# Delta rule: the triangular inversion in skewed steps with gate chunks between them, and heads turned inside the output product

### What is the reference?

```python
def chunk_gated_delta_rule(q, k, v, g, beta):
    ...
    L = jnp.where(strict, jnp.einsum('bhnid,bhnjd->bhnij', k_beta, k) * decay, 0.0)
    A = jnp.eye(C, dtype=L.dtype) + L
    rhs = jnp.concatenate([v_beta, k_beta * jnp.exp(g)[..., None]], axis=-1)
    sol = lax.linalg.triangular_solve(A, rhs, left_side=True, lower=True)
    ...

def gdn_mixer(h, w_in, conv_w, a_log, dt_bias, norm_g, w_out):
    ...
    qkv, gate, b_raw, a_raw = jnp.split(proj, ...)
    qkv = jax.nn.silu(causal_depthwise_conv(qkv, conv_w))
    ...
    o = chunk_gated_delta_rule(q, k, v, g, beta)
    o = rmsnorm(o, norm_g) * jax.nn.silu(gate.reshape(B, S, GDN_HEADS, GDN_DV).astype(f32))
    return o.reshape(B, S, GDN_V).astype(h.dtype) @ w_out
```

### What was edited?

Each level's quarter becomes a step. Step t does the first product of its own quarter and the second product of step t - 2. ScalarE takes the first product out of PSUM, negated and unmasked; VectorE writes the second product into the inverse where a mask is set, with a predicated copy. Eight of the sixteen gate chunks (gate blocks 0 and 1) stand between the steps, with their results in two other buffers; the other eight stand one or two at a time between the state products. Two heads are turned ahead of the output product and each other head inside it.

```diff
-        gdn_after = [("score", 6), ("score", 7), ("invert", 0), ("conv", last), ("invert", 1), ("conv", last + 1), ("evac", 0),
-                     ("after_conv", last), ("invert", 2), ("after_conv", last + 1), ("conv", last + 2), ("invert", 3), ("conv", last + 3),
-                     ("after_conv", last + 2), ("invert", 4), ("after_conv", last + 3), *[("invert", n) for n in range(5, LEVELS)]]
+        gdn_after = [("score", 6), ("score", 7), ("invert", 0), ("conv", last), ("gate", (0, 0)), ("conv", last + 1), ("evac", 0),
+                     ("gate", (0, 1)), ("after_conv", last), ("gate", (0, 2)), ("after_conv", last + 1), ("conv", last + 2),
+                     ("step", 0), ("step", 1), ("step", 2), ("conv", last + 3), ("gate", (0, 3)), ("step", 3), ("after_conv", last + 2),
+                     ("step", 4), ("step", 5), ("after_conv", last + 3), ("gate", (1, 0)), ("step", 6), ("step", 7), ("step", 8),
+                     ("gate", (1, 1)), ("step", 9), ("step", 10), ("step", 11), ("gate", (1, 2)), ("step", 12), ("step", 13),
+                     ("step", 14), ("gate", (1, 3)), *[("step", n) for n in range(15, GDN_STEPS + 2)]]
...
 TensorE:
+                def step_of(t):
+                    m = t - 2
+                    if m >= 0:
+                        n, q = gdn_step(m)
+                        pe.wait_ge(S["gdn_y_ready"], m + 1)
+                        if n >= 2:
+                            pe.wait_ge(S["gdn_inv_turned"], 4 * (min(n, 5) - 2) + q + 1)
                         for name in gdn_products_of(n):
                             lhs, rhs = ("inv_t", "y") if name == "inv" else ("y", "inv_t")
                             see["tp_free"].wait(pe, back=1)
                             see["tp_ready"].up(four(bank(tp, see["tp_ready"].n % 2), lhs, rhs, q))
                             see["tp_free"].n += 1
-                        unit[q] = see["tp_ready"].n - 1
+                        unit[m] = see["tp_ready"].n - 1
+                    if t < GDN_STEPS:
+                        n, q = gdn_step(t)
+                        if n > 1:
+                            turned(unit[t - 4])
+                        else:
+                            pe.wait_ge(S["gdn_pairs_ready"], q + 1)
+                        if t >= 2:
+                            pe.wait_ge(S["gdn_y_ready"], t - 1)
+                        see["gdn_ly_ready"].up(four(bank(mx, t % 2), "lt", "inv", q))
...
-                product(gate_g, 3, norm_t)
+                gate_chunk((3, 2))
+                gate_chunk((3, 3))
                 u0 = see["tp_ready"].n
-                for h in range(GDN_H):
+                def turn_head(h):
                     pe.wait_ge(S["gdn_o_normed"], h + 1)
                     turn_tokens(gate, GDN_V, 2 * h)
-                finish(out_g, inner_t, need=last_of(u0))
+                def need_head(k):
+                    if 2 <= k // 2 + 1 < GDN_H:
+                        turn_head(k // 2 + 1)
+                    turned(u0 + k // 2)
+                turn_head(0)
+                turn_head(1)
+                finish(out_g, inner_t, need=need_head)
...
 ScalarE:
+                def step_of(t):
+                    ...
+                        see["gdn_y_ready"].up(act.activation(gdn_t["y"][:, q * BANK:(q + 1) * BANK], bank(mx, t % 2), ACT.Copy, scale=-1.0))
...
 VectorE:
-                    for q in range(4):
-                        see["gdn_ly_ready"].take(dve)
-                        see["gdn_y_ready"].up(dve.tensor_tensor(heads(part("y", q)), heads(bank(mx, q % 2)), mask, ALU.mult))
-                    for q in range(4):
-                        for name in gdn_products_of(n):
-                            see["tp_ready"].take(dve)
-                            see["tp_free"].up(dve.tensor_tensor(part(name, q), part(name, q), bank(tp, unit()), ALU.subtract))
-                        if 2 << n <= SQUARE:
-                            see["tp_free"].wait(dve)
-                            see["gdn_inv_turned"].up(dve.transpose(part("inv_t", q), part("inv", q)))
+                def step_of(t):
+                    if t < 2:
+                        return
+                    n, q = gdn_step(t - 2)
+                    for name in gdn_products_of(n):
+                        see["tp_ready"].take(dve)
+                        mask = four_of((3 + n) * P if name == "inv" else (3 + LEVELS + n - 5) * P)
+                        see["tp_free"].up(dve.copy_predicated(heads(part(name, q)), mask.bitcast(U32), heads(bank(tp, unit()))))
+                    if 2 << n <= SQUARE:
+                        see["tp_free"].wait(dve)
+                        see["gdn_inv_turned"].up(dve.transpose(part("inv_t", q), part("inv", q)))
...
+                gated(0)
+                gated(1)
+                for h in range(GDN_H):
+                    if h + 2 < GDN_H:
+                        gated(h + 2)
+                    if h >= 2:
+                        feed.to(out_g.chunk0 + HEAD + h - 1)
                     lo_part(inner_t, 2 * h, lambda k: ROWS["gdn_o"] + k % 2)
```

More of the change, by code:

```diff
@@ L32 @@
 LEVELS = 7
+GDN_STEPS = 4 * (LEVELS - 1)
 DIFF_H, DIFF_DH = 8, 64
@@ L68, in shape_constants @@
     after = (p[:, None] > p[None, :]).astype(np.float32)
-    gdn = np.concatenate([upto, after, np.ones((P, P), np.float32), pairs[:, :, 1].reshape(P, -1)], axis=1)
+    gdn = np.concatenate([upto, after, np.ones((P, P), np.float32), pairs[:, :, 1].reshape(P, -1), pairs[:, 5:, 0].reshape(P, -1)],
+                         axis=1)
     rel = np.arange(2 * SEQ - 1)
@@ L432, in build @@
         gdn_t["state"] = gdn_t["o1"] = gdn_t["inv"]
-        gdn_t["k0"] = gdn_t["conv"]
+        gdn_t["k0"] = gdn_t["gate"][:, 0:GDN_H * P]
         gdn_t["sq"] = gdn_t["y"][:, 0:2 * BANK]
@@ L452, in build, with gdn_step, gdn_early_gate @@
         last = 2 * qkv_blocks - 4
-        gdn_after = [("score", 6), ("score", 7), ("invert", 0), ("conv", last), ("invert", 1), ("conv", last + 1), ("evac", 0),
-                     ("after_conv", last), ("invert", 2), ("after_conv", last + 1), ("conv", last + 2), ("invert", 3), ("conv", last + 3),
-                     ("after_conv", last + 2), ("invert", 4), ("after_conv", last + 3), *[("invert", n) for n in range(5, LEVELS)]]
+        gdn_after = [("score", 6), ("score", 7), ("invert", 0), ("conv", last), ("gate", (0, 0)), ("conv", last + 1), ("evac", 0),
[4 more added lines that the diff above has]
+                     ("step", 14), ("gate", (1, 3)), *[("step", n) for n in range(15, GDN_STEPS + 2)]]
+        def gdn_step(n):
+            return 1 + n // 4, n % 4
+        def gdn_early_gate(i):
+            return gdn_t[("block", "conv")[i]]
         def gdn_products_of(n):
@@ L735, in wait_bank, with product @@
                     wait_evacuated(pe, g, i, part, back=2)
-            def product(g, i, xt, part=0, k0=0, need=None, between=None, step=1):
-                wait_bank(g, i, part)
+            def product(g, i, xt, part=0, k0=0, need=None, between=None, only=None):
+                if only in (None, 0):
+                    wait_bank(g, i, part)
                 kt, w = g.parts[part][0:2]
                 for p, (n, k, nk, _) in enumerate(g.chunks):
-                    if n != part:
+                    if n != part or only not in (None, p):
                         continue
@@ L1073, in gdn, with four, invert @@
                 unit = {}
[L1075 to L1087, removed]
-                    for q in range(4):
[L1089 to L1095, removed]
-                    for q in range(4):
-                        see["gdn_y_ready"].take(pe)
+                def four(dst, lhs, rhs, q):
+                    for c in range(4):
+                        cols = slice(q * BANK + c * P, q * BANK + (c + 1) * P)
+                        last = pe.matmul(dst[:, c * P:(c + 1) * P], gdn_t[lhs][:, cols], gdn_t[rhs][:, cols], start=True, stop=True)
+                    return last
+                def invert(_):
+                    pe.wait_ge(S["gdn_s_taken"], 8)
+                def step_of(t):
[5 more added lines that the diff above has]
+                            pe.wait_ge(S["gdn_inv_turned"], 4 * (min(n, 5) - 2) + q + 1)
                         for name in gdn_products_of(n):
@@ L1102, in invert, with gate_chunk @@
                             see["tp_free"].n += 1
-                        unit[q] = see["tp_ready"].n - 1
+                        unit[m] = see["tp_ready"].n - 1
[8 more added lines that the diff above has]
+                        see["gdn_ly_ready"].up(four(bank(mx, t % 2), "lt", "inv", q))
+                def gate_chunk(at):
+                    product(gate_g, at[0], norm_t, only=at[1])
                 blocks = qkv_g.times
-                steps = dict(conv=conv, after_conv=after_conv, decay=decay, reach=reach, score=score, invert=invert, evac=lambda n: None)
+                steps = dict(conv=conv, after_conv=after_conv, decay=decay, reach=reach, score=score, invert=invert, step=step_of,
```

(120 more changed lines are left out.)

### What does the profiler show before the change?

The page is one execution under the profiler, slowest core; times in us unless marked ns, Lnnn a source line. Parts: engine busy times, 40 slices in busy tenths (PEclk is TensorE's granted clock), DMA queues, the critical chain, the costliest instruction groups (busy, mean ns, idle before and its releaser), DMA issues.

```text
span 2104.0 us, 26766 instructions
## 1 busy us (share of the span) xinstructions
PE 1975.8 (94%) x9568; PEld 1657.9 (79%) x9568; DVE 1263.7 (60%) x1670; ACT 971.9 (46%) x1418; POOL 106.2 (5%) x124
## 2 busy tenths in 40 slices
PE   9999977999999999699999999976989999989998
PEld 7887766888878888588888887866878888878886
DVE  5554587655545558755555464878555556665554
ACT  5444434544455454754444544641264543334454
POOL 1000043000000000000000000010000001200000
PEclk9999898999999999899999998988999999999999
DMA  7655331555676655056565554530135453426463
GB/s 224 189 182 180 90 110 41 167 182 178 197 241 202 187 173 190 11 170 189 171 199 190 170 166 144 160 95 1 41 120 172 144 168 110 125 83 209 155 185 120
DMA packets 215924, 317.22 MB, mean 151 GB/s; under 512 B 16642, under 2 KB 115192, under 8 KB 215568
## 3 DMA queue, kind: packets, MB, share of 16 engines
q1 hardware_dynamic: 212704, 306.76, 46.7%
q0 software_dynamic: 3056, 9.07, 1.3%
q10 hardware_dynamic: 64, 0.02, 0.0%
HBM read 314.74 MB, written 3.16 MB: 151 GB/s over the span
## 4 chain that ended last, share of the span: by engine, by line
PE 85%; DVE 8%; ACT 3%; issue 2%; DMA 0%; POOL 0%; SPq 0%; DVEq 0%; ACTq 0%; POOLq 0%
PE acc L754 49%; PE acc L759 25%; PE tp L715 4%; PE tp L843 1%; PE mx L1084 1%; PE tp L1084 1%; DVE arena L2168 1%; PE mx L924 1%; ACT arena L1300 1%; DVE w_lo L1753 1%; DVE arena L1965 1%; PE mx L1124 1%; PE tp L1124 1%; DVE arena L2249 1%; PE mx L1195 0%
## 5 line engine op out<-in xcount | busy, mean ns | idle before, releaser
L1753 DVE TENSOR_TENSOR w_lo<-w_raw,w_hi 128x1024 fp32r<-128x1024 f32 (+1 forms) x589 | 715.2, 1221 | 540.7 <-ACT w_hi L1274 538.6
L1274 ACT ACTIVATE w_hi<-w_raw 128x1024 fp32r<-128x1024 f32 (+1 forms) x589 | 613.8, 1048 | 696.2 <-PE acc L759 675.9
L754 PE MATMUL acc<-w_hi,norm_hi 128*128 128x512 f32 (+3 forms) x1536 | 484.9, 397 | 11.1 <-DVE norm_lo L1772 10.5
L754 PE MATMUL acc<-w_hi,norm_lo 128*128 128x512 f32 (+3 forms) x1536 | 473.6, 390 | 0.0
L759 PE MATMUL acc<-w_lo,norm_hi 128*128 128x512 f32 (+3 forms) x1536 | 408.4, 389 | 0.0
L754 PEld LDWEIGHTS acc<-w_hi,norm_lo 128*128 128x128 f32 x1536 | 291.5, 192 | 60.1
L754 PEld LDWEIGHTS acc<-w_hi,norm_hi 128*128 128x128 f32 x1536 | 284.7, 192 | 67.0 <-DVE norm_lo L1772 10.4
L759 PEld LDWEIGHTS acc<-w_lo,norm_hi 128*128 128x128 f32 x1536 | 290.5, 193 | 58.8
L754 PE MATMUL acc<-w_hi,inner_hi 128*128 128x512 f32 (+1 forms) x864 | 267.7, 391 | 1.5 <-issue 1.5
L754 PE MATMUL acc<-w_hi,inner_lo 128*128 128x512 f32 (+1 forms) x864 | 263.3, 386 | 0.0
L759 PE MATMUL acc<-w_lo,inner_hi 128*128 128x512 f32 (+1 forms) x864 | 226.2, 384 | 0.0
(11 more groups left out here) (278 smaller groups left out, 1437.9 us busy)
## 6 DMA issues: line engine op xcount, KB each, us to landing
w_raw<-in_ffn_w_gu SPq DMA_DIRECT2D x352, 256.0 KB, 3.0
w_raw<-in_ffn_w_down SPq DMA_DIRECT2D x88, 512.0 KB, 4.5
w_raw<-in_pool_w_in SPq DMA_DIRECT2D x64, 512.0 KB, 3.6
w_raw<-in_gdn_w_in SPq DMA_DIRECT2D x48, 512.0 KB, 3.8
w_raw<-in_pool_w_out SPq DMA_DIRECT2D x32, 512.0 KB, 4.2
w_raw<-in_mla_w_in SPq DMA_DIRECT2D x26, 512.0 KB, 3.6
w_raw<-in_gla_w_in SPq DMA_DIRECT2D x24, 512.0 KB, 3.6
w_raw<-in_diff_w_in SPq DMA_DIRECT2D x24, 512.0 KB, 4.3
```

Of the source, the lines that this page charges most:

```text
L754: pe.matmul(acc_of(g, i, part, tok, 0, w), t[:, tile * SEQ + tok * P:tile * SEQ + (tok + 1) * P], b_hi, start=t is hi and k + kk == 0, sto ...
L1274: act.activation(slot(w_hi, g, i, p, 0, n), slot(w_raw, g, i, p, 0, n), ACT.Copy).then_inc(S["rounded"], 1)
L1753: dve.tensor_tensor(slot(w_lo, g, i, p, 0, n), slot(w_raw, g, i, p, 0, n), slot(w_hi, g, i, p, 0, n).bitcast(F32), ALU.subtract).then_inc( ...
```

### How long did it take before?

| | |
|---|---|
| median of three runs | 2103.45 us |
| profiled execution: its own time, and the span of its records | 2105.75 us, 2104.0 us |
| TensorE (PE) busy | 1975.8 us, 94% |
| weight loads (PEld) busy | 1657.9 us, 79% |
| VectorE (DVE) busy | 1263.7 us, 60% |
| ScalarE (ACT) busy | 971.9 us, 46% |
| chain that ended last, by engine | PE 85%, DVE 8%, ACT 3%, issue 2% |
| mean DMA rate | 151 GB/s |

### What happened to the run time?

New time over old: 0.9936, so faster.

The changed kernel takes 2089.22 us, the median of five runs (2088.18 to 2094.39), against 2103.45 us: 14.2 us less, a ratio of 0.9936 with a 95% interval of 0.9919 to 0.9953. The profiled execution took 2088.82 us, its span is 2087.0 us. Two of the five runs, 2094.1 and 2094.4 us, lie some 5 us above the other three, with a mean granted clock of 0.967 against 0.970 and 0.971; the profile is of one of the quicker three.

The account below looks back on a forecast made before the run. TensorE was taken to set the pace, losing time to waits. Gains of 13 us in the inversion, 3 to 4 from the heads and about 2 of clock, less 1 to 2 for short chunks, gave 17 us: 2086 us, range 2074 to 2097.

Parts of the forecast that it names:

- 13 us from fewer waits in the inversion: Inversion: of TensorE's 25 us idle, some 8 stay and 4 more as small waits, so 13 us are gained.
- VectorE is freed of 16.1 us of masked copies.: Inversion: 16.1 us of masked copies (L2242) go from VectorE to ScalarE, whose 0.7 us copies were expected to overlap.
- TensorE stays the bound: Inversion with eight gate chunks inside: TensorE has about 62 + 22 us of work, VectorE about 66.
- A predicated write costs what the subtraction did.: Inversion, VectorE: predicated writes replace 18.8 us of L2246 at an assumed same 0.67 us each.
- The way to 2110 us: Two-pass predicated writes add 19 us on VectorE, state products expose evictions by some 7 us; slower by over 0.2%: chance 0.06.
- Of the 25 us idle, 8 stay under the pair stage and 4 as small waits.: Inversion: VectorE's 11 us pair stage, unshortened with two chunks under it, leaves some 8 us idle; small waits 4 more.
- Fuller work gives back 2 us of low clock.: TensorE around the change: fuller work should give back about 2 us lost to low clock in the thin stretches.
- Turning the heads inside the output product recovers 3 to 4 of 7 us.: Heads' transposes: 3 to 4 of 7 us waiting recovered, not all, as VectorE has 3.8 us per head against TensorE's 3.7.
- Short chunks cost 1 to 2 us between the state products.: Between the state products: the short chunks left there may cost 1 to 2 us.

### Why the prediction came near, and which of its terms were off

The forecast was 2086 us, 17 us less; 14.2 were measured. It summed 13 us from fewer waits in the inversion, 2 from the clock, 3 to 4 from turning the heads inside the output product, less 1 to 2 for shorter chunks between the state products.

**The main cause.** The inversion got 13.0 us shorter, 108.4 to 95.4 us with eight gate chunks counted in both, and two things carry it, almost additively. The order of the steps carries 7.1 to 7.3: with the skewed order alone (copies on VectorE, chunks behind the last step) the inversion took 101.2 us, and with the old order but the chunks between its levels it took 102.6, against 95.4 with both. The chunks carry the other 5.7 (108.4 to 102.6). The order is shown by an even comparison: with copies on VectorE and chunks between, the skewed form took 95.4 us with 81.8 us of VectorE work, the old form 102.6 us with the same 81.8. Only 1.9 us of that difference is TensorE's idle time (19.4 against 17.5 us); the two long waits of the old form, 2.7 and 3.3 us for masked copies, have counterparts of 2.6 and 2.3 us in the skew. The other 5.3 us are busy time for the same products (83.2 against 77.9 us): in the old form TensorE worked 10.2 us at the lower clock and in the skew 6.6, which is an estimated 1.8 us, and most of its groups of four products were followed late, as told below: at the full clock 28 of 46 against 5 of 49. Without the chunks the 7.1 us of the order are 3.8 of idle and 3.4 of busy time. The predicated write came with the order in these runs; the skew with a subtraction was not tried.

**"VectorE is freed of 16.1 us of masked copies."** True of its busy time, worth nothing for the end. With the copies back on VectorE the kernel took 2090.4 us and the inversion 95.39 us, as in the change. Only with the chunks gone as well did the offload show, 2.3 us (101.2 against 98.9). The forecast had said that TensorE stays the bound, which agrees; it gave the offload no price of its own, and beside the chunks there is none.

**"A predicated write costs what the subtraction did."** Yes: 0.73 us against 0.67. The way to 2110 us, through two passes a write, did not occur.

**"Of the 25 us idle, 8 stay under the pair stage and 4 as small waits."** Before and after, the inversion's stretch:

```profile
1410.06:1496.65 86.59, 61.45 (x457) 56.37 (x457) 72.00 (x120) 8.11 (x14) 1.27 (x1) 0.90 0.00 1
1408.51:1503.90 95.39, 77.62 (x552) 71.36 (x552) 68.51 (x104) 31.91 (x50) 1.29 (x1) 0.95 0.15 45
```

The first number held: 8.4 us for the convolution's block. The second was mis-sized: 9.4 us and not 4. 17.8 us of the stretch stayed idle (95.39 less 77.62 busy), the rest being mainly waits of 2.4, 3.1 and 2.3 us in the first steps: for an eviction that stands on VectorE behind a weight split of the early chunks, for a copy that stands on ScalarE behind its part of the convolution, and for a write that stands on VectorE behind the convolution and a weight split. So the waits fell by 7.4 us (25.1 to 17.8) and not by 13. That the inversion still got 13.0 us shorter is luck: some clock, and short pauses that the forecast did not count, made up for it.

**"Fuller work gives back 2 us of low clock."** About right. TensorE's work at the lower of its two levels, 1.2 GHz (a granted clock of 0.50), in the inversion and in the tail, first before and then after the change:

```profile
1414.76:1428.41 13.65, 5.43 (x24) 5.16 (x25) 11.13 (x19) 0.63 (x1) 0.00 (x0) 0.50 0.01 1
1465.96:1469.37 3.41, 3.41 (x18) 3.41 (x17) 1.12 (x3) 0.00 (x0) 0.00 (x0) 0.50 0.00 0
1568.36:1582.01 13.65, 8.86 (x32) 6.96 (x31) 10.23 (x20) 5.99 (x13) 0.00 (x0) 0.50 0.30 106
```

```profile
1420.08:1426.91 6.83, 3.41 (x10) 2.89 (x11) 5.08 (x12) 2.30 (x4) 0.00 (x0) 0.50 0.02 2
1437.15:1440.56 3.41, 2.95 (x14) 2.95 (x15) 0.80 (x2) 0.90 (x2) 0.00 (x0) 0.50 0.00 0
1553.20:1563.44 10.24, 7.38 (x21) 5.67 (x22) 7.61 (x18) 4.17 (x8) 0.00 (x0) 0.50 0.38 119
```

It fell from 8.8 to 6.4 us in the inversion and from 8.9 to 7.4 in the tail. About half of such time is lost (two products of 512 columns took 1.05 us there and 0.62 otherwise, sixteen of 128 columns 3.62 and 1.95), so an estimated 1.2 and 0.7 us came back.

**What the forecast did not count.** TensorE's busy time in the inversion, for the same work, fell from 61.5 to 55.9 us (77.62 less 21.8 for the chunks), 5.6 us. The clock is 1.2 of it. The other 4.4 are short pauses that the records do not show as idle, since the ends of products are modelled. Four products keep TensorE for 0.89 us when the next four follow without a wait. At the full clock 30 of 45 such groups before the change, and 2 of 49 after it, were followed later than 0.91 us after their start; beyond the recorded idle time this adds up to 4.5 us before and to nothing after. With the old order and the chunks between its levels, a level with no wait over 0.2 us took 7.9 us (1467.19 to 1475.11), and the same products in four steps 7.2. The 7.4 us of waits, the 1.2 of clock and the 4.4 of pauses make the 13.0.

**"Turning the heads inside the output product recovers 3 to 4 of 7 us."** This term missed: the waits of the tail fell by 1.3 us (7.0 to 5.8), and with the clock the tail gained 2.1. The forecast looked at VectorE's work per head, which it put at 3.8 us against TensorE's 3.7, and not at what stands ahead of the first. Inside the output product no head was waited for: TensorE took 3.2 us a head (1563.28 to 1566.57) and VectorE's three items for it 3.0 (a low part of 0.88, a gated head of 0.87 and a weight split of 1.22). VectorE's program has two weight splits ahead of the reciprocal of the norms; they wait for ScalarE, which rounds those chunks only after its square root, and so the reciprocal came 3.3 us late and TensorE waited 4.7 us. With the reciprocal and one head ahead of the splits, or two heads, the tail was 2.4 us shorter (56.3 against 58.6), and the wait moved on, to the second head (2.4 us) or to the parts of the turned heads (3.3 us), which stand behind ScalarE's gate eviction.

**"Short chunks cost 1 to 2 us between the state products."** They cost nothing: from the first product with the inverse to the low part of the last gate chunk it took 67.1 us against 67.0 for the same work.

In all, the stage got 15.0 us shorter in the traces, 13.0 in the inversion and 2.1 in the tail, and the medians of the runs differ by 14.2, with an interval of some 10 to 17 us. Whether the two kernels with the reciprocal ahead of the splits (ratios 0.9929 and 0.9921) are quicker than the change (0.9936) is not settled by the runs, whose intervals overlap; those results rest on one trace each. Not tried: moving the last convolution blocks ahead of the pair stage, where the largest wait is left.

### What carries over to other kernels?

Where two engines hand quarters of a chain back and forth level by level, put the second product of each quarter two steps behind its first, just ahead of the first product of the quarter two steps on: this order alone was worth 7 us here, with the same work on both engines, and beside the chunks more by closing short pauses and keeping the clock up than by removing long waits. Independent chunks were worth 6 us more; in the skewed order the wait under a stage that VectorE does alone fell from 13.9 to 8.4 us with them. Work taken from VectorE, which was not the bound, paid nothing while the chunks stood there, and 2.3 us without them. Ahead of a short chain to the next stage, look at what stands before it in each engine's program: weight splits made ahead of their use, waiting for another engine, held a reciprocal by 3.3 us here.

### What did the runs show of the hardware?

A pass of 512 fp32 columns from PSUM took 0.67 to 0.73 us on VectorE as a subtraction, a negated copy or a predicated write with a broadcast mask, and 0.60 us as a negated copy on ScalarE.

After a wait of 8.4 us under the pair stage TensorE came back at the lower of its two levels, 1.2 GHz: the granted clock was 0.50 from 1420.08 to 1426.91 us, and the first three pairs of products of the gate chunk that began at 1424.27 took 1.20, 1.05 and 0.99 us. The Trainium skill, "TensorE: Matmul & The Clock Gate", Part 1, says that the throttled state is the default and that activity releases it; the trace agrees, since the clock fell while TensorE stood idle and was back at 2.4 GHz inside this chunk, where the pair that began at 1426.95 took 0.63 us.

A change of ScalarE's table cost 1.3 us: the load at 1548.69 us took 1.28, its function began at 1549.98, and the instruction before it had ended at 1548.67. The Trainium skill, "ScalarE: Activation LUTs", section "What ACT_TABLE_LOAD costs", gives about 1283 ns for the load, which the trace matches, and about 1380 ns of drain beside it, which the trace does not show here; by these rows a switch costs 1.3 us and not 2.66.
